# Skip term taken from TensorE to GpSimd and VectorE, mix bias of the even cores to VectorE, and new orders, in a hybrid encoder step on eight cores

## The diff under test

The skip term becomes one f32 product on GpSimd (step ad, 128x1024, into AD), which VectorE adds to psQ in place, half by half, ahead of its product with silu(z). The two diagonal matrices and their set-up go away. The eight turning products of ZS stand together at the head of the first ym. On the even cores (nf is 0 there) the products that lay the mix bias into psQ go, and VectorE adds the bias in psQ ahead of its product. The sample rows of the bias get a buffer of their own (rowsC). The first four blocks of w_ada are loaded ahead of x and the masks. All ORDERS lists that have these steps are new; one of them is shown. Even cores may now place dt steps in OPEN.

```diff
 """.split()
 
 ORDERS["head"]["HALF0"] = """
-xb.0 tp.0 tb xa.0 lx o.0 mc hd tp.1 o.1 sl.0 bt em.0 shd tx xb.1 cb hc o.2 sg.0 xa.1 em.1 mz o.3 m2 zs ew.0 sg.1 ew.1
-ms xa.2 hu tp.2 xb.2 z.0 ye.0 oe ze.0 ym.0 gg z.1 gl sl.1 ym.1 ye.1 sl.2 ze.1
+xa.0 tp.0 xb.0 ad lx tb o.0 hd o.1 tx hc bt shd mc sl.0 em.0 em.1 tp.1 xa.1 xb.1 zs cb o.2 sg.0 ew.0 ew.1 mz o.3 sg.1
+ms xa.2 xb.2 hu tp.2 z.0 ye.0 oe m2 ze.0 ym.0 gg sl.1 ym.1 sl.2 gl ze.1 ye.1 z.1
...
@@ -269,7 +269,11 @@
     else:
         for token in orders["OPEN"]:
             kind, rest = entry(token)
-            add(True, kind, *rest)
+            if kind in ("dt", "dq", "dp", "cu", "ce"):
+                with_dt[rest[0] + LAG] = rest[0]
+                add(True, kind, rest[0] + LAG)
+            else:
+                add(True, kind, *rest)
         for m in range(nm - 1):
             alone(m)
         last_of_part1(nm - 1 + LAG)
@@ -298,7 +302,7 @@
                     add(s_ and sm and a == SI, "shd", j)
                 elif kind in ("ms", "hu") and rest:
                     add(True, kind, a, j, n)
-                elif kind in ("hd", "lx", "tb", "bt", "tx", "mc", "cb", "mz", "zs", "ms", "hu"):
+                elif kind in ("hd", "lx", "tb", "bt", "tx", "mc", "cb", "mz", "zs", "ms", "hu", "ad"):
                     add(s_, kind, a, j)
                 elif kind in ("em", "sg", "ew", "ye", "ym"):
                     add(s_, kind, a, j, n)
...
+        ad_full, skip_in = sem("ad_full"), sem("skip_in")
+        bias_in = sem("bias_in")
...
@@ -682,7 +688,9 @@
                     e.dma_start(out=ada[blk % 4][:].rearrange("p k m -> p (k m)"), in_=w_ada[blk]).then_inc(d_ada[blk % 4], 16)
                 e.dma_start(out=rowsA[0:NV, :], in_=bada_g).then_inc(d_rows, 16)
                 e.dma_start(out=rowsB[0:NV, :, :], in_=gpost5.rearrange("j (g m) -> j g m", m=128)).then_inc(d_rows, 16)
-                e.dma_start(out=rowsB[33:34, :, :], in_=bs_d[sm]).then_inc(d_rows, 16)
+                if sm:
+                    e.dma_start(out=rowsC[33:34, :, :], in_=bs_d[1]).then_inc(d_rows, 16)
+                e.dma_start(out=rowsB[33:34, :, :], in_=bs_d[0]).then_inc(d_rows, 16)
                 e.dma_start(out=rowsA[32:34, :], in_=brow_d).then_inc(d_rows, 16)
                 load_x(*loads[2])
                 for step in plan:
@@ -692,10 +700,6 @@
                     elif kind == "gt":
                         e.wait_ge(gr5_ready, 1)
                         e.dma_start(out=gr5_d, in_=gate5[0:NV, :]).then_inc(d_gr5, 16)
-                    elif kind == "ws" and step[2] == 3:
-                        if step[1] == 0:
-                            e.wait_ge(o_free, o_use[("ws", 0, 2)])
-                            e.dma_start(out=rowsB[33:34, :, :], in_=bs_d[0]).then_inc(d_rows, 16)
                     elif kind == "ev" and step[1] == "M" and step[3] == 1:
                         s = step[2]
                         p = pair_no("M", s)
@@ -952,6 +956,14 @@
                         e.tensor_tensor(out=vhat[j][:], in0=vhat[j][:], in1=gvB[:], op=ALU.mult).then_inc(vg_full, 1)
                     elif kind == "p2":
                         part1_over(e)
+                    elif kind == "ad":
+                        _, s, j = step
+                        n_ = N["ad"][step]
+                        e.wait_ge(conv_out, N["sl"][("sl", nf + s, 3)])
+                        if n_ > 1:
+                            e.wait_ge(skip_in, 2 * (n_ - 1))
+                        e.tensor_tensor(out=AD[:], in0=A_of(nf + s)[:, :, j * 128:(j + 1) * 128],
+                                        in1=Dp[:, :, None].to_broadcast([128, 8, 128]), op=ALU.mult).then_inc(ad_full, 1)
                     elif kind == "m2":
                         _, s, j = step
                         ch = chunk(s, j)
@@ -1215,13 +1227,13 @@
                             e.wait_ge(o_free, o_use[("ws", 1, 2)])
                         e.wait_ge(vg_full, N["vn"][("vn", s, j)])
                         for hf in range(2):
-                            e.matmul(psQ[:, hf * 512:(hf + 1) * 512], lhsT=identB,
-                                     rhs=(Rhl_s if is_sample(s) else Rhl)[:, 4 * hf:4 * hf + 4, :],
-                                     start=True, stop=False)
+                            if nf:
+                                e.matmul(psQ[:, hf * 512:(hf + 1) * 512], lhsT=identB, rhs=Rhl[:, 4 * hf:4 * hf + 4, :],
+                                         start=True, stop=False)
                             for q in range(4):
                                 gr = 4 * hf + q
                                 r = e.matmul(psQ[:, gr * 128:(gr + 1) * 128], lhsT=vhat[j][:, gr * 128:(gr + 1) * 128],
-                                             rhs=(WsT_s if is_sample(s) else WsT)[:, gr, :], start=False, stop=(q == 3))
+                                             rhs=(WsT_s if is_sample(s) else WsT)[:, gr, :], start=(q == 0 and not nf), stop=(q == 3))
                             r.then_inc(q_full, 1)
                     elif kind == "mz":
                         _, s, j = step
@@ -1262,13 +1274,9 @@
                         if hh == 0:
                             q_take(q_use[("ym", s, j)])
                             e.wait_ge(q_free, 2 * q_use[("mz", s, j)])
-                            e.wait_ge(diag_ready, 4)
-                        for i in range(4 * hh, 4 * hh + 4):
-                            for part_ in range(2):
-                                e.matmul(psQ[:, i * 128:(i + 1) * 128], lhsT=diagD[part_][:, i, :],
-                                         rhs=A_of(nf + s)[:, i, j * 128:(j + 1) * 128], start=(part_ == 0 and i == 4 * hh), stop=False)
-                            e.matmul(psQ[:, i * 128:(i + 1) * 128], lhsT=ZS[:, i * 128:(i + 1) * 128], rhs=identB,
-                                     start=False, stop=False)
+                            for i in range(8):
+                                e.matmul(psQ[:, i * 128:(i + 1) * 128], lhsT=ZS[:, i * 128:(i + 1) * 128], rhs=identB,
+                                         start=(i % 4 == 0), stop=False)
                         e.wait_ge(ewm_full, N["em"][("em", s, j, hh)])
                         for hl in range(8):
                             h = hh * 8 + hl
@@ -1311,10 +1319,10 @@
                         r.then_inc(o_full, 1)
                     elif kind == "ws" and step[2] == 2:
                         o_take(o_use[step])
-                        e.wait_ge(d_rows, 64 + 16 * step[1] * sm)
+                        e.wait_ge(d_rows, 64 + 16 * sm)
                         for gr in range(8):
                             r = e.matmul(psO[:, gr * 128:(gr + 1) * 128], lhsT=rowsA[32:34, gr * 128:(gr + 1) * 128],
-                                         rhs=rowsB[32:34, gr, :], start=True, stop=True)
+                                         rhs=(rowsB if step[1] else rowsC)[32:34, gr, :], start=True, stop=True)
                         r.then_inc(o_full, 1)
                     elif kind == "gg":
                         for v in range(2 + sm):
@@ -1419,7 +1427,9 @@
                             b_, n_ = g_use[("tb", g - 2)]
                             e.wait_ge(g_full[b_], n_)
                         if t == 0 and g >= nf + 2:
-                            e.wait_ge(q_full, q_full_at(("ym", g - nf - 2, 1)))
+                            e.wait_ge(ad_full, N["ad"][("ad", g - nf - 2, 1)])
+                            b_, n_ = g_use[("tx", g - nf - 2, 1)]
+                            e.wait_ge(g_full[b_], n_)
                         if t == 4 and g >= nf + 2:
                             b_, n_ = g_use[("cb", g - nf - 2, 1)]
                             e.wait_ge(g_full[b_], n_)
@@ -1505,9 +1515,7 @@
                                      ).then_inc(o_free, 1)
                     elif kind == "ws" and step[2] == 1:
                         e.wait_ge(o_full, o_use[step])
-                        if step[1] and sm:
-                            e.wait_ge(o_full, o_use[("ws", 0, 2)])
-                        e.copy(out=rowsB[32:33, :, :], in_=psO[32:33, :].rearrange("p (g t) -> p g t", g=8)).then_inc(o_free, 1)
+                        e.copy(out=(rowsB if step[1] else rowsC)[32:33, :, :], in_=psO[32:33, :].rearrange("p (g t) -> p g t", g=8)).then_inc(o_free, 1)
                     elif kind == "ws" and step[2] == 2:
                         e.wait_ge(o_full, o_use[step])
                         e.copy(out=(Rhl[:] if step[1] else Rhl_s), in_=psO[:].rearrange("p (g t) -> p g t", g=8)).then_inc(o_free, 1)
@@ -1717,6 +1725,10 @@
                         b_, n_ = g_use[("u", s, 3)]
                         e.wait_ge(g_free[b_], n_)
                         e.wait_ge(q_full, q_full_at(("mx", s, j)))
+                        if not nf:
+                            e.tensor_tensor(out=psQ[:].rearrange("p (g t) -> p g t", g=8), in0=psQ[:].rearrange("p (g t) -> p g t", g=8),
```

(76 more changed lines are left out.)

23 lines of the change are left out of this document (11 added, 12 removed).

## The program it belongs to

```python
y, ssm_new = ssd_scan(xs, dt, a, bm, cm, ssm_prev)          # 16 heads x 64, chunks, state 128
y = y + d_skip[:, None] * xs                                # the skip term
ssd_out = y.reshape(bsz, L, SSD_WIDTH) * silu(z)
...
mixed = einsum('gts,bnsgd->bntgd', tril(w_s), layer_norm(v, g_v, beta_v)) + b_s   # 8 groups x 128, chunk 128
gmlp_out = silu(gt) * u * mixed
mix = concatenate([ssd_out, gmlp_out], axis=-1) @ w_out
out = x + gate * rms_norm(mix, g_post)
```

## Baseline

| | before |
|---|---|
| time, median of 3 runs | 1423.7 us |
| the profiled execution's own time | 1424.94 us |
| its span, slowest core (2) | 1423.4 us |
| spans of cores 0, 2, 4, 6 | 1420.4 to 1423.4 us |
| spans of cores 1, 3, 5, 7 | 1364.8 to 1368.2 us |
| granted TensorE clock, even / odd cores | 0.970 to 0.971 / 0.976 to 0.979 |
| TensorE busy | 1346.4 us (95%) |
| VectorE busy | 812.3 us (57%) |
| ScalarE busy | 786.9 us (55%) |
| GpSimd busy | 728.5 us (51%) |

### Its profile

The page is one execution under the profiler, slowest core; times in us unless marked ns, Lnnn a source line. Parts: engine busy times, 40 slices in busy tenths (PEclk is TensorE's granted clock), DMA queues, the critical chain, the costliest instruction groups (busy, mean ns, idle before and its releaser), DMA issues.

```text
span 1423.4 us, 31339 instructions; the slowest of 8 cores (1364.8 to 1423.4 us)
## 1 busy us (share of the span) xinstructions
PE 1346.4 (95%) x10988; PEld 938.8 (66%) x10988; DVE 812.3 (57%) x1595; ACT 786.9 (55%) x1267; POOL 728.5 (51%) x530
## 2 busy tenths in 40 slices
...
DMA packets 58645, 148.36 MB, mean 104 GB/s; under 512 B 4721, under 2 KB 27276, under 8 KB 55732
## 3 DMA queue, kind: packets, MB, share of 16 engines
...
## 4 chain that ended last, share of the span: by engine, by line
PE 89%; DMA 4%; DVE 2%; issue 2%; ACT 1%; POOL 1%; SPq 0%; DVEq 0%; POOLq 0%; ACTq 0%
PE psG L1047 20%; PE psO L1293 18%; PE psX L1089 14%; PE psO L1114 9%; PE psX L1047 9%; DMA wu<-w_in 3%; PE psQ L1268 2%; PE psG L1258 2%; PE psQ L1277 2%; DMA ada<-w_ada 1%; PE psQ L1198 1%; PE psQ L1270 1%; PE psG L1166 1%; PE psQ L1223 1%; PE psQ L1218 1%
## 5 line engine op out<-in xcount | busy, mean ns | idle before, releaser
L1641 DVE SCALAR_TENSOR_TENSOR acc<-psX,smallc,acc 128x256 f32<-128x256 f32 x684 | 286.0, 477 | 82.5 <-ACT acc L1405 80.6
L979 POOL TENSOR_TENSOR EW<-EW,mCBT 128x1024 bf16<-128x1024 bf16 x76 | 160.6, 2126 | 166.4 <-ACT EW L1538 166.4
L1089 PE MATMUL psX<-hT,wx 128*128 128x259 bf16 (+1 forms) x1824 | 223.4, 275 | 1.2 <-DVE acc L1641 1.2
L1089 PEld LDWEIGHTS psX<-hT,wx 128*128 128x128 bf16 x1824 | 173.7, 97 | 35.4 <-issue 2.6
L1405 ACT ACTIVATE acc<-psX,smallc 128x256 f32<-128x256 f32 x228 | 126.5, 563 | 119.5 <-PE psX L1089 119.2
L1114 PE MATMUL psO<-wv,hM 128*128 128x512 bf16 x608 | 142.0, 388 | 6.7 <-ACT vhat L1504 4.8
L968 POOL TENSOR_TENSOR M<-DA,cmF 128x1024 bf16<-128x1024 f32 x76 | 142.7, 1900 | 10.0 <-DMA gc_scr<-bufC 9.6
L1047 PE MATMUL psG<-hT,wz 128*128 128x256 bf16 x1216 | 147.4, 278 | 0.0
L1293 PE MATMUL psO<-wout,bufB 128*128 128x512 bf16 x608 | 143.4, 379 | 0.0
L952 POOL TENSOR_TENSOR vhat<-vhat,gvBb 128x1024 bf16<-128x1024 bf16 x38 | 81.4, 2143 | 115.8 <-ACT vhat L1504 112.9
L1293 PE MATMUL psO<-wout,gC 128*128 128x512 bf16 x608 | 137.6, 379 | 1.5 <-DVE tmpo L1852 1.2
...
## 6 DMA issues: line engine op xcount, KB each, us to landing
...
```

The costliest lines, as they stand in the source:

```text
L979: e.tensor_tensor(out=EW[:, hh * 8:(hh + 1) * 8, :], in0=EW[:, hh * 8:(hh + 1) * 8, :], in1=mCBT[:, hh:hh + 1, :].to_broadcast([128, 8, 12 ...
L1089: r = e.matmul(dst, lhsT=wx[:, t // 2, kc, (2 * (t % 2) + c) * 128:(2 * (t % 2) + c + 1) * 128], rhs=hT[g % 2][:, kc, 4:260] if g == nf + ...
L1641: op = e.scalar_tensor_tensor(out=dst, in0=src, scalar=cw[:, i, k:k + 1], in1=dst, op0=ALU.mult, op1=ALU.add)
```

## Timing with the edit

Faster: a run takes 2.9% less time than it did.

The changed kernel takes 1382.2 us (median of 5 runs, 1381.05 the fastest) against 1423.7 us. The ratio is 0.9705, with a 95% interval of 0.9686 to 0.9724: faster by 41.5 us. One run of 1469.58 us fell in a slower state, in which the cores of one die show a lower clock whatever the kernel; it is left out of the ratio, and without it the changed kernel's median is 1381.8 us.

A forecast was written before the change was run, and what follows sets the result against it. The prediction took TensorE on the even cores to bound the kernel: 1423.7 us less 49.7 us of removed products and 4 us at the start, plus 6 us given back, makes 1376 us, range 1364 to 1396.

The forecast's parts named there:

- TensorE as the limit: Even cores, both parts: TensorE is busy 330.0 of 330 and 299.9 of 300 us, so what leaves it shortens the kernel.
- the skip term: Part two: 16 diagonal products leave TensorE in each of 38 blocks, 0.88 us a block, 33.4 us together.
- the bias: Mix blocks of part one: two products of 512 columns leave TensorE in each of 38, together 16.3 us.
- the chain's rate: TensorE's profile before: two diagonal products shown in 0.11 us, two products of 512 columns in 0.43 us.
- the start: Kernel start: the rowsB transfer (5.79 us) can leave the chain and w_ada comes sooner, counted as 4 us.
- the give-back: Even cores: 6 us returned because psQ, one buffer, is held longer and fuller engines answer later.
- Both still fit: Part two, block of about 20 us: VectorE at 16.1 us and GpSimd at 15.0 us still have room for the added work.
- The way to the other side: psQ: TensorE waits through every added pass (1.36 and 1.22 us), 98 us against 54 saved, 1468 us; called unlikely, slower 0.05.

## Review

### Why the prediction was right, and which term was off

**TensorE as the limit.** The prediction said that on the even cores TensorE bounds both parts, so what leaves it shortens the kernel. That held, and it is the main cause: taking the skip term's diagonal products and the bias products off TensorE gives most of the gain, in orders that suit the moved work. With the skip term put back alone the kernel took 1408.3 us, 26.1 us more than the changed 1382.2 us; with the mix bias put back alone 1393.0 us, 10.8 us more. The start gives 4.6 us (first mix product at 110.1 us instead of 114.7, mean of the four even cores), and as much with the old orders (109.5). There TensorE's wait for the transfer of rowsB is gone (2.9 us on core 2), while its waits for w_ada stayed (14.8 us before, 15.3 after); no run separates the two changes of the loads.

These three add up to the 41.5 us that were measured, and that is partly chance: no run put both operations back. In the runs with one put back, the new orders by themselves gained 5.4 us in the mix stretch, and lost 1.7 us in the scan stretch and 1.6 us behind it, against the kernel before.

**The sizes.** It was forecast that the skip term gives 33.4 us and the bias 16.3 us, as products at the chain's rate (0.055 us and 0.215 us each), and the start 4 us. The rate was about right: a usual super (two blocks) of part two fell from 41.1 to 39.5 us where 1.8 us were taken away, one of part one from 24.5 to 23.7 us where 0.86 us were. The term that missed in size is the give-back, put at 6 us. The forecast was 47.7 us of net gain (1376 us), the measurement 41.5 us, so 12 us came back. VectorE's adds of the skip term are 6.6 us of it: without them the kernel took 1375.6 us. The part in usual supers (0.3 us each) is short stalls ahead of the products that need psQ next, and up to half of the 6.6 us can be the clock.

The rest lies at the end, where no later block's work fills TensorE's waits. From the start of the last four blocks' scan to the end of core 2's span it was 76.5 us before and 80.9 us after, though four blocks of diagonal products (3.5 us) went, so 7.9 us came back there. That is more than the 5.6 us left to explain, as on core 2 the start and, apart from the adds, the usual supers of part two gained about 2 us each more than forecast. The adds are not the cause (81.2 us without them). With the skip term back on TensorE it was 78.3 us, with GpSimd's product made once 79.9 us, so the new orders hold about 2 us of it and GpSimd's product about 1 us. In this stretch the granted clock was 0.93 before and 0.89 after, and TensorE waited 5.1 us in two waits for VectorE to empty psO, against 0.9 us in one before. How the remainder splits between these is not shown.

**"Both still fit".** The step argued that VectorE at 16.1 us and GpSimd at 15.0 us of a 20 us block have room, by their averages. It held only with a fitting place for the moved work in the lists, and this was not said. The same operations in the old orders took 1428.2 us in the mean, against 1424.5 us for the kernel before on that chip: nothing gained, 0.3% lost. GpSimd, at 73% busy, did its 1.85 us product ahead of two other products and the 0.5 us root (a step over 128x1 numbers) on which VectorE's emptying of psO, the PSUM tile of the output projection, hangs, and TensorE waited 27.2 us in 20 waits for that emptying. Moving that one product to an earlier place in the lists brought 1400.9 us, the rest of the reordering 1382.2 us.

**The way to the other side.** The strongest counter-case was psQ held longer by the added passes, at up to 98 us (1468 us). Nothing near it came: between 800 and 1300 us TensorE's waits in the changed kernel are 2.2 us in all, and the short stalls that do not show as waits are part of the adds' 6.6 us. The large danger lay elsewhere, in GpSimd's queue in front of a small instruction that guards another PSUM tile, psO.

**The mix stretch.** 16.7 us were gained where 16.3 were forecast, and the agreement is partly chance: with the bias on TensorE again the stretch grew by 11.3 us to 474.0 us, 5.4 us below the 479.4 us of before. So the move is worth 11 to 13 us and the new orders the rest, nearly all of it in the first super. Under the old orders the move gave 9.7 us there.

Why the add is VectorE's and only the product GpSimd's: the Trainium skill, in the "GPSIMD Engine Reference", section "Engine selection", says that GpSimd has no port to PSUM. No run here shows that.
